# Experts' weights copied to bf16 in DRAM during convolution and attention, and loaded from the copies by SyncE

## What was changed

GpSimd issues DRAM-to-DRAM DMAs, each for one half (64 rows of 6144) of an expert, that cast wcat (float32) into wb (bf16): 44 halves of layer 0, spread over the steps k of the convolution, and 58 of layer 1 over those of the attention stream. At most four halves are under way. Copied are experts 3 to 31 in layer 1, and in layer 0 those of them with e % 4 != 2. In the expert phases SyncE loads a copied expert from wb without a cast, at the same point of the order (DN of expert i - 3 done); the others are still loaded by GpSimd. In the convolution, the waits of GpSimd's loop are now tied to the steps k. To stay within the number of semaphores, d_w is made outside the convolution and used again for d_z and d_att, with the counts shifted by 16; these lines are left out here.

```diff
+    wb = [nc.dram_tensor("wb%d" % l, [NE * 128, 6144], BF16).ap() for l in range(2)]
...
+        COPIED = [[e for e in range(3, NE) if e % 4 != 2], list(range(3, NE))]
+        COPY_NO = {le: n for n, le in enumerate([(l, e, hf) for l in range(2) for e in COPIED[l] for hf in range(2)])}
+        WEIGHTS = {}
+        for l in range(2):
+            for e in range(NE):
+                own = d_wh if e in COPIED[l] else d_we
+                WEIGHTS[(l, e)] = (own[e % 3], 16 * (1 + sum(s is own[e % 3] for s, v in WEIGHTS.values())))
+
         def load_w(l, e):
-            p = e % 3
-            pool.dma_start(out=arena[:, p, :], in_=wcat_d[l][e * 128:(e + 1) * 128, :]).then_inc(d_we[p], 16)
+            pool.dma_start(out=arena[:, e % 3, :], in_=wcat_d[l][e * 128:(e + 1) * 128, :]).then_inc(d_we[e % 3], 16)
+
+        def copy_w(l, e, hf):
+            n = COPY_NO[(l, e, hf)]
+            a = e * 128 + 64 * hf
+            if n >= 4:
+                pool.wait_ge(d_cp[n % 4], 16 * (n // 4))
+            pool.dma_start(out=wb[l][a:a + 64, :], in_=wcat_d[l][a:a + 64, :]).then_inc(d_cp[n % 4], 16)
+
+        def load_copy(l, e):
+            for hf in range(2):
+                n = COPY_NO[(l, e, hf)]
+                sp.wait_ge(d_cp[n % 4], 16 * (n // 4 + 1))
+            sp.dma_start(out=arena[:, e % 3, :], in_=wb[l][e * 128:(e + 1) * 128, :]).then_inc(d_wh[e % 3], 16)
...
                 pool.wait_ge(r_zr, 16)
-                for gi in range(NT):
-                    if gi == 5:
+                halves = [(e, hf) for e in COPIED[0] for hf in range(2)]
+                sent = 0
+                for k in range(LAST + 1):
+                    while sent < len(halves) and k >= 14 + 5 * sent // 4:
+                        if sent % 2 == 0:
+                            pool.wait_ge(s_jv, min(k, NK))
+                        copy_w(0, *halves[sent])
+                        sent += 1
+                    if k == NK:
                         pool.wait_ge(s_jv, NK)
                         for e in range(3):
                             load_w(0, e)
-                    pool_send(S, gi)
+                    if (gi := routing_at(k, 17)) is not None:
+                        pool_send(S, gi)
...
                         p = i % 2
+                        if i + 3 in COPIED[l]:
+                            sp.wait_ge(m_dt, k0 + k + 1)
+                            load_copy(l, i + 3)
                         sp.wait_ge(m_ym, 32 * l + i + 1)
                         sp.dma_start(out=ys[i * 128:(i + 1) * 128, :], in_=ym[p][:].bitcast(I32)).then_inc(d_ym[p], 16)
...
                     if kind == "m":
-                        if i + 3 < NE:
+                        if i + 3 < NE and i + 3 not in COPIED[l]:
                             load_w(l, i + 3)
...
-                        pe.wait_ge(d_we[i % 3], arrived(l, i, 3, NE))
+                        pe.wait_ge(*WEIGHTS[(l, i)])
...
+                halves = [(e, hf) for e in COPIED[1] for hf in range(2)]
+                sent = 0
                 for k in range(LAST + 1):
+                    if sent < len(halves) and k >= 4 + 7 * sent // 4:
+                        copy_w(1, *halves[sent])
+                        sent += 1
```

More of the change, by code:

```diff
@@ L105, in build_program @@
     d_con = sem("d_con")
-    d_we = sems("d_we", 3)
+    d_we, d_wh = sems("d_we", 3), sems("d_wh", 3)
+    d_cp = sems("d_cp", 4)
     r_sq, r_ss, r_ln, r_rs, r_xn, r_xb, r_rt, r_lg, r_lt, r_v, r_ge, r_de, r_pl, r_rw, r_xr, r_ov = [
@@ L110, in build_program @@
     r_zr = sem("r_zr")
+    d_w = sems("d_w", 8)
     with ExitStack() as es:
@@ L508, in phase_conv @@
             d_x = sems("d_x", NT)
-            d_w = sems("d_w", 8)
             d_wo, d_cw = sem("d_wout"), sem("d_cw")
@@ L805, in build_program @@
         d_ym, d_yh, d_yo = sems("d_ym", 2), sems("d_yh", 2), sems("d_yo", 2)
-        d_att = sems("d_att", 4)
+        d_att = [d_w[6], d_w[7]] + sems("d_att", 2)
         def expert_items(J):
@@ L1098, in build_program @@
         z_mx, z_st, z_tr, z_ad = [sem("z_" + k) for k in ("mx", "st", "tr", "ad")]
-        d_z = [sems("d_za", 6), sems("d_zb", 6)]
+        d_z = [d_w[0:6], sems("d_zb", 6)]
+        Z0 = 16
         def phase_stream(st_):
@@ L1254, in stream_pe @@
                             if ti == 0:
-                                pe.wait_ge(d_att[0], 16)
+                                pe.wait_ge(d_att[0], 32)
                             else:
@@ L1273, in stream_pe @@
                         if ti == 0:
-                            pe.wait_ge(d_att[1], 16)
+                            pe.wait_ge(d_att[1], 32)
                         for b in range(n // 128):
@@ L1446, in stream_act @@
                     if (bb := block_at(k, 0)) is not None:
-                        act.wait_ge(d_z[0][bb % 2], 16 * (bb // 2 + 1))
+                        act.wait_ge(d_z[0][bb % 2], Z0 + 16 * (bb // 2 + 1))
                         act.activation(out=y1[bb % 2][:], in_=y1[bb % 2][:], func=AF.Copy, scale=slotw[0][:, bb, 0:1]).then_inc(z_mx, 1)
@@ L1570, in end_act @@
                     if b < NB:
-                        act.wait_ge(d_z[0][b % RING], before[b % RING] + 16 * (b // RING + 1))
+                        act.wait_ge(d_z[0][b % RING], Z0 + before[b % RING] + 16 * (b // RING + 1))
                         act.activation(out=y1[b % RING][:], in_=y1[b % RING][:], func=AF.Copy, scale=slotw[1][:, b, 0:1]).then_inc(f_zm, 1)
```

## What the kernel has to compute

```python
def hierarchical_moe(xn, rg_w, rg_b, re_w, re_b, w_gate, w_up, w_down):
    ...
    g_idx = jnp.argmax(g_logits, axis=-1)                  # one of 4 groups
    top_v, top_i = lax.top_k(e_sel, TOP_K)                 # 2 of its 8 experts
    top_w = jax.nn.softmax(top_v, axis=-1) * g_w
    ...
    for e in range(N_EXPERTS):                             # 32
        hdn = jax.nn.silu(t @ w_gate[e]) * (t @ w_up[e])   # 1024 -> 256
        out = out + (hdn * combine[:, e:e + 1]) @ w_down[e]
    return out.reshape(shape)
```

## Baseline

| what | before |
|---|---|
| time, median of 3 runs (lowest to highest) | 2119.93 us (2106.95 to 2146.54) |
| profiled execution: its time, span of the slowest core | 2115.08 us, 2114.0 us |
| spans of the 8 cores | 2076.0 to 2114.0 us |
| mean granted TensorE clock | 0.819 to 0.832 |
| busy: PE, DVE, ACT, POOL | 1418.9, 803.8, 774.8, 526.7 us |
| DMA share of software queue, of hardware queue | 46.1%, 9.7% |
| first and last issue of a main expert's load | 354.7 us, 1972.3 us |

### Its profile

One profiled execution on the slowest core, in us unless ns is written; L12 is line 12 of the kernel. 1 busy time (PEld: TensorE's weight loads), 2 busy tenths in 40 slices (PEclk: granted clock), 3 DMA queues, 4 the chain that ended last, 5 costly groups with the idle time before them and its releaser, 6 DMA issues.

```text
span 2114.0 us, 34392 instructions; the slowest of 8 cores (2076.0 to 2114.0 us)
## 1 busy us (share of the span) xinstructions
PE 1418.9 (67%) x11459; PEld 989.5 (47%) x11459; DVE 803.8 (38%) x2072; ACT 774.8 (37%) x1286; POOL 526.7 (25%) x551
## 2 busy tenths in 40 slices
PE   0599998346676777337888877877625677677733
PEld 0588786234555555223344433442314455555532
DVE  0468787721222222122333354443542122222256
ACT  0355554212222232233554455453312232323343
POOL 2000101252222231333333222220125232322161
PEclk9999999768888898756788788886767898888956
DMA  9920103458999899661111101000245999999786
GB/s 169 275 97 12 40 23 69 122 125 160 198 195 192 165 195 195 145 138 43 43 43 43 43 21 43 21 21 10 64 116 110 207 205 199 208 197 196 147 259 218
DMA packets 93777, 262.73 MB, mean 124 GB/s; under 512 B 33945, under 2 KB 44569, under 8 KB 84776
## 3 DMA queue, kind: packets, MB, share of 16 engines
q0 software_dynamic: 58384, 188.56, 46.1%
q1 hardware_dynamic: 35224, 71.98, 9.7%
HBM read 514.28 MB, written 111.67 MB: 296 GB/s over the span
## 4 chain that ended last, share of the span: by engine, by line
PE 42%; DMA 27%; DVE 9%; issue 7%; ACT 7%; POOL 3%; SPq 2%; POOLq 1%; another core or an unknown queue 1%; DVEq 0%; ACTq 0%
DMA sb_wov<-wcat,sb_o_rw 20%; PE psb L973 8%; PE psb L585 7%; PE psb L1267 4%; PE psb L1309 3%; PE psb L1356 3%; PE psb L998 3%; PE psb L263 2%; PE psb L602 2%; PE psb L937 2%; PE psb L1358 2%; SPq L184 2%; DMA sb_arena<-wcat,sb_o_rw 2%; DMA sb_cw<-cw 1%; PE psb L989 1%
## 5 line engine op out<-in xcount | busy, mean ns | idle before, releaser
L1073 DVE TENSOR_TENSOR sb_hd<-psb,sb_sil 128x320 bf16<-128x320 f32 (+1 forms) x128 | 58.6, 458 | 603.6 <-PE psb L973 562.7
L585 PE MATMUL psb<-sb_xnA,sb_arena 128*128 128x256 bf16 (+1 forms) x1728 | 189.5, 269 | 4.9 <-DVE sb_xnA L727 3.4
L973 PE MATMUL psb<-sb_xU,sb_arena 128*128 128x128 bf16 x1056 | 92.8, 268 | 143.6 <-DMA sb_arena<-wcat,sb_o_rw 137.6
L161 POOL DMA_INDIRECT xs<-sb_xr,sb_slot x66 | 66.3, 1004 | 484.5 <-DVE sb_slotw L423 427.5
L585 PEld LDWEIGHTS psb<-sb_xnA,sb_arena 128*128 128x128 bf16 x1728 | 161.3, 99 | 24.3 <-issue 7.1
L973 PE MATMUL psb<-sb_xT,sb_arena 128*128 128x160 bf16 x2048 | 154.4, 234 | 13.8 <-ACT sb_xT L1019 7.9
L1027 ACT ACTIVATE sb_sil<-psb 128x320 f32<-128x320 f32 (+1 forms) x128 | 52.5, 410 | 300.5 <-PE psb L973 296.7
L973 PEld LDWEIGHTS psb<-sb_xT,sb_arena 128*128 128x128 bf16 x2048 | 142.1, 98 | 40.6 <-issue 40.6
L973 PEld LDWEIGHTS psb<-sb_xU,sb_arena 128*128 128x128 bf16 x1056 | 86.5, 124 | 158.9 <-issue 158.9
L973 PE MATMUL psb<-sb_xU,sb_wov 128*128 128x128 bf16 x992 | 84.5, 263 | 102.1 <-DMA sb_wov<-wcat,sb_o_rw 100.9
L1375 ACT ACTIVATE sb_PT<-psb 128x1024 bf16<-128x1024 f32 x64 | 65.3, 1021 | 219.5 <-PE psb L1358 219.2
(11 more groups left out here) (230 smaller groups left out, 2877.2 us busy)
## 6 DMA issues: line engine op xcount, KB each, us to landing
sb_arena<-wcat POOLq DMA_DIRECT2D x64, 1536.0 KB
ys<-sb_ym SPq DMA_DIRECT2D x64, 512.0 KB
sb_xg<-xs SPq DMA_DIRECT2D x64, 256.0 KB
xs<-sb_xr POOLq DMA_DIRECT2D x1, 10240.0 KB, 108.0
sb_h<-xT POOLq DMA_DIRECT2D x8, 1024.0 KB, 69.1
ys<-sb_yh SPq DMA_DIRECT2D x64, 128.0 KB
outT<-sb_ob SPq DMA_DIRECT2D x8, 1024.0 KB, 4.5
sb_arena<-w_in POOLq DMA_DIRECT2D x8, 768.0 KB, 31.8
```

The lines of the kernel that those rows point to most:

```text
L161: return pool.indirect_dma_start(out=table, out_offset=bass.IndirectOffsetOnAxis(ap=index, axis=0), in_=in_, in_offset=None, bounds_check= ...
L585: ins = pe.matmul(ph(bank + part // 2, part % 2, n), lhsT=wcol(j, c, part), rhs=xn[ti % 2][:, c, :n], start=(c == 0), stop=(c == NCH - 1))
L973: ins = pe.matmul(psum[bank][:, f * n:(f + 1) * n], lhsT=w_[:, col:col + 128], rhs=x_[:, c, 0:n], start=(c == 0), stop=(c == NCH - 1))
```

## Expected

DMA engines were taken to bound the expert phases. 2120 - 175 (loads) + 40 (copies) = 1985 us, less a few for denser TensorE: 1975 us predicted, 8 times in 10 within 1905 to 2050; faster by over 2% 0.88.

## Timing with the edit

Run time went up by 1.8%.

The change makes the kernel slower: 2158.42 us median (2149.53 to 2191.86, 5 runs) against 2119.93 us before (2106.95 to 2167.39, 5 runs). The ratio is 1.0185, 95% interval 1.0149 to 1.0221, some 39 us more, where 145 us less had been forecast. Some executions of most kernels here fall in a slower state: the ratios compare executions outside it, and the profiled execution of the change (2191.86 us, 33 us over the median) lies in it.

The account below looks back on a forecast made before the run.

Parts of the forecast that it names:

- I had put 40 us: Cost of the copies over the whole kernel: 25 us in the convolution and 15 us in attention.
- That the expert phases are bound by the DMA engines, and TensorE would be next: Expert phases: 12.6 us of DMA per turn falls to 7.0, under TensorE's 8.8; the turn becomes an estimated 9.6 us.
- A saving of 175 us, 3 us in each of 58 turns: Both expert phases: bf16 loads save about 3 us in each of 58 turns, 175 us, capped near 238 us.
- The rate for the bf16 loads: Expert phases: at the hardware queue's 0.36 MB/us, a bf16 main expert's 1.57 MB take 4.3 us.
- Half an expert's copy costs 5 us of all DMA engines: Convolution and attention: each DRAM-to-DRAM copy of half an expert takes about 5 us of all engines.
- the strongest way to miss: DRAM-to-DRAM casts at half the rate on eight cores: convolution 100 us late, attention 60 us, time 2105 us.
- In the convolution 220 us of copies, and a late end of 25 us: Convolution: 44 halves, one per 4.6 us, make 220 us, fill the queue, delay token scatters; 25 us added.
- In attention the copies fit; 15 us for delayed gathers: Attention: 58 halves, 290 us of some 600, fit; 15 us added for delayed gathers and GpSimd's issue.

## Afterwards

### Why the prediction was wrong

**The main cause: the copies cost 188 us where I had put 40 us.** With the copies in place and every expert still loaded from float32, the kernel took 2305.8 us against 2117.4 us; with the loads from copies and almost no copying, 1969.6 us. The two effects, +188 and -148 us, account for the measured 2158.4 us; forecast had been +40 and -175 us. Of the 188 us, 107 came before the first expert phase and 79 in the stream of attention.

**That the expert phases are bound by the DMA engines, and TensorE would be next: the first right, the second not settled.** Before, the DMA share was 1.02 and a turn (one main expert and one overflow item) took 12.6 us. With bf16 loads and almost no copying the turn of the second expert phase took 9.5 us; the prediction had said 9.6 us. The match is in part luck: at a DMA share of 0.89 a turn's DMA work is 8.5 us, where 7.0 us had been forecast, and TensorE was busy 7.8 us in each turn at a granted clock of 1.00, where 8.8 us had been forecast. On cores 4 to 7 of that run TensorE was busy 179.5 to 190.0 of 200 us at DMA shares of 0.92 to 0.97, so neither had much room. On the slowest core TensorE was busy 163.97 us, none of its listed waits was for a DMA, and the chain of waits leaves 26.9% of the stretch with something that the profile does not name: what holds that core stays open.

**A saving of 175 us, 3 us in each of 58 turns: nearly right.** With the loads in place and almost no copying the kernel gained 148 us: the expert phases went from 432.8 to 367.2 us and from 402.7 to 319.2 us. The missing part lies in layer 0, where a turn still took 10.3 us ((803.1 - 474.2) / 32), and where one expert in four and the first three stay float32. The rate for the bf16 loads was too high: I had taken 0.36 MB/us from the hardware queue's rows; with the loads in it that queue moved 53.11 MB in 86.3% of 200 us, 0.31 MB/us.

**Half an expert's copy costs 5 us of all DMA engines: the step that failed.** It measured 7.6 us (30.4 us from issue to landing with four in flight, at a DMA share of 99.4%). The prediction had halved the 9.9 us of a whole expert's load into SBUF. But a load's destination is SBUF, and a copy's is DRAM: 1.57 MB are read and 0.79 MB written there. Counted by bytes that pass the DRAM side the rates agree: the casting copy 2.36 MB in 7.6 us, 310 GB/s; the copy without a cast 1.57 MB in 5.2 us, 302 GB/s; the expert phase before, 24.51 MB read at twice their size and 15.54 MB of the hardware queue in 200 us, 323 GB/s. The cast shows no price of its own: the casting loads read 49.02 MB in 79.3% of 200 us, 309 GB/s, and the hardware queue with the bf16 loads moved its 53.11 MB at 308 GB/s. I named dearer copies as the strongest way to miss, and gave it 2105 us; the rate that I scaled there was a guess, and this count would have given 7.3 us (2.36 MB at 323 GB/s) from the rows that I had. The Trainium skill, HBM Reference, Specifications (TRN2), states about 358 GB/s for each core when both cores of a pair stream; the five rates here, with all eight cores at it, lie below that. Whether it is the memory or the 16 engines of a core that stops these rates at 302 to 323 GB/s no run here shows; one with fewer cores active was not made.

**"In the convolution 220 us of copies, and a late end of 25 us": the consequence.** 44 halves of 7.6 us are 334 us, where the schedule has 202 us (one per 4.6 us), so the backlog grows from the first copy on. GpSimd, which may have four copies under way, stood 220.2 us for copies between 150 and 560 us. The token scatters go out in its one queue behind them: in the run with the copies alone they landed 27.4 us after issue. ScalarE waited 121.1 us for them in the same stretch (its row buffers are four; before, no such wait was among the listed ones), which stops the routing, then TensorE, which was busy 51.52 of 80 us from 240 to 320 us, at a mean granted clock of 0.83. The first expert phase began 105 us late. The proof by size: with 10 instead of 22 experts of layer 0 copied, the share in the convolution was 0.53 to 0.60, TensorE was busy 80.00 of 80 us, the phase began at 437.0 us (before: 439.9), and the kernel took 2103.6 us. The Trainium skill, DMA: Bandwidth & Descriptors, Two DMAs through the same engine are not ordered, says that within one queue of one DMA engine descriptors start in order; the late scatters agree with it.

**"In attention the copies fit; 15 us for delayed gathers": wrong by 63 us, by the place more than by the volume.** 58 halves do fit (the share was 0.57 in 1100 to 1200 us), yet the stream grew by 78 us. A mean share hides both ends. At the start GpSimd runs ahead of the other engines, issues four copies beside the loads of the attention weights, and then stands 23.4 us before the fifth and 10.5 us before the sixth. The fourth pair of gathers goes out only behind that, 62.6 us after the first gather (before: 31.4 us), and lands 28.8 us later; ScalarE stood for it for 28.3 us ahead of its work for the next projection. With the first copy moved from step 4 to step 16 and their spacing hardly changed, the stream was 45 us shorter, and the kernel took 2113.3 us beside 2103.8 us of the kernel before. The price counts too: with copies that do not cast, at 5.2 us for each half and the same start, the stream grew by 52 us. At the end the last scatters stand behind five copies and the loads of the first three experts, all issued in the 21 us before them: 39.2 us in the chain, against 15.7 us before. That end was not tried by itself, and 33 us of the stream's growth were left with the late start.

### What to carry to other kernels

Price a DRAM-to-DRAM transfer by the bytes read plus the bytes written on the DRAM side, against a measured rate of the same kernel, with all cores active. A pre-pass that reads 2x, writes 1x and is read once more is dear: here it paid only where it fitted into idle time (10 experts of layer 0 copied instead of 22, 2103.6 us against 2117.4 us), and then by 0.7%. Count the queue, not the mean share, and look at what else is in the queue. Keep such filler work out of the first steps of a phase, where another item of the same queue is awaited and no slack exists (45 us here). The last steps look the same in the chain of waits, but were not tried.

### What was not expected

- The effects of copies and loads add up (2158.0 against 2158.42 us, with some 15 us of uncertainty in each), though both go over the same DMA engines: they act in different phases.
- A DRAM-to-DRAM cast of half an expert took 7.6 us at full share, one of the same written bytes without a cast 5.2 us; a whole expert's cast into SBUF took 9.9 us, less than its two halves in DRAM (15.2 us).
- In the expert phase with bf16 loads the granted clock was 1.00, where it had been 0.90 with the same work spread thinner (958 against 729 matmuls in 100 us).
